# A two-model forward pass: the first slab behind each boundary gets a place of its own and is loaded and split in mid projection; the order of the post-norm's products and of the convolution's diagonals is changed

**Profiler page.** How to read it: one execution, slowest core, us unless ns; L and a number is a source line. 1 busy time by engine, 2 the same in 40 slices (tenths; PEclk the granted TensorE clock), 3 DMA queues, 4 the chain that set the end, 5 groups by cost and what they waited for, 6 DMA issues and landing times.

```text
span 2265.3 us, 43576 instructions
## 1 busy us (share of the span) xinstructions
PE 2183.9 (96%) x16332; PEld 2004.7 (88%) x16355; DVE 1517.3 (67%) x2444; ACT 1010.4 (45%) x1363; POOL 461.7 (20%) x492
## 2 busy tenths in 40 slices
PE   6999999999999979999999999999999999989999
PEld 5998779988899869799889987799889999869999
DVE  6874868847688577488578848788465545655653
ACT  4334555534455433455443345555353342444342
POOL 2220005500135240035212200055013200100330
PEclk9999999999999989999999999999999999899999
DMA  5555135555545543245555551355545555104554
GB/s 171 185 185 185 38 119 185 185 188 171 195 149 185 184 133 130 75 158 185 182 173 187 183 190 42 110 178 185 193 151 168 176 172 182 55 1 132 185 188 145
DMA packets 299894, 350.28 MB, mean 155 GB/s; under 512 B 7494, under 2 KB 254940, under 8 KB 299804
## 3 DMA queue, kind: packets, MB, share of 16 engines
q1 hardware_dynamic: 298082, 347.07, 46.9%
q10 hardware_dynamic: 1466, 1.80, 0.2%
q0 software_dynamic: 256, 0.17, 0.0%
HBM read 346.34 MB, written 2.68 MB: 154 GB/s over the span
## 4 chain that ended last, share of the span: by engine, by line
PE 87%; DVE 7%; ACT 3%; DMA 1%; issue 1%; SPq 0%; ACTq 0%; DVEq 0%
PE ps L1991 26%; PE ps L1993 25%; PE ps L1992 25%; DVE w_lo L1473 2%; PE ps L2326 2%; ACT w_hi L1097 1%; PE ps L2297 1%; PE ps L2273 1%; DVE res L1594 1%; PE ps L2284 1%; DVE scaled_out L1588 1%; DVE a_lo L1498 1%; PE ps L931 1%; DVE hstat L1531 1%; PE ps L2267 0%
## 5 line engine op out<-in xcount | busy, mean ns | idle before, releaser
L1473 DVE TENSOR_TENSOR w_lo<-raw,w_hi 128x2048 fp32r<-128x2048 f32 (+2 forms) x328 | 734.6, 2240 | 518.9 <-ACT w_hi L1097 518.8
L1991 PE MATMUL ps<-a_hi,w_hi 128*128 128x256 f32 (+1 forms) x3352 | 954.4, 285 | 15.1 <-DVE w_lo L1473 7.4
L1992 PE MATMUL ps<-a_lo,w_hi 128*128 128x256 f32 (+1 forms) x3352 | 949.4, 283 | 0.0
L1993 PE MATMUL ps<-a_hi,w_lo 128*128 128x256 f32 (+1 forms) x3352 | 949.2, 283 | 0.0
L1097 ACT CAST w_hi<-raw 128x2048 fp32r<-128x2048 f32 (+2 forms) x328 | 606.7, 1850 | 613.0 <-PE ps L1993 588.8
L1991 PEld LDWEIGHTS ps<-a_hi,w_hi 128*128 128x128 f32 x3352 | 636.0, 190 | 19.8 <-DVE w_lo L1473 14.4
L1993 PEld LDWEIGHTS ps<-a_hi,w_lo 128*128 128x128 f32 x3352 | 636.7, 190 | 0.0
L1992 PEld LDWEIGHTS ps<-a_lo,w_hi 128*128 128x128 f32 x3352 | 633.2, 189 | 0.1
L1919 POOL TENSOR_TENSOR hs<-sg,cv 128x256 f32<-128x256 f32 x88 | 65.3, 742 | 728.4 <-DVE cv L1756 728.4
L1926 POOL CAST hid_hi<-hs 128x256 f32 (+3 forms) x132 | 137.9, 1045 | 324.8 <-DVE hs L1802 310.6
L1993 PE MATMUL ps<-w_hi,hid_lo 128*128 128x512 f32 x480 | 189.6, 395 | 0.0
(11 more groups left out here) (279 smaller groups left out, 2473.0 us busy)
## 6 DMA issues: line engine op xcount, KB each, us to landing
raw<-in_ffn_w_in_dram SPq DMA_DIRECT2D x88, 1024.0 KB, 5.0
raw<-in_attn_w_qkv_dram SPq DMA_DIRECT2D x72, 1024.0 KB, 5.0
raw<-in_ffn_w_out_dram SPq DMA_DIRECT2D x32, 1024.0 KB, 5.1
raw<-in_ffn_w_gate_dram SPq DMA_DIRECT2D x22, 1024.0 KB, 5.3
raw<-in_ffn_w_up_dram SPq DMA_DIRECT2D x22, 1024.0 KB, 5.2
raw<-in_ffn_w_down_dram SPq DMA_DIRECT2D x16, 896.0 KB, 4.8
raw<-in_ffn_w_out_dram SPq DMA_DIRECT2D x16, 768.0 KB, 4.4
raw<-in_sc_w_in_dram SPq DMA_DIRECT2D x12, 1024.0 KB, 5.1
```

The source lines that it names most:

```text
L1473: dve.tensor_tensor(o, src, hi.bitcast(F32), ALU.subtract).then_inc(lo_ready, 1)
L1991: pe.matmul(o, wh, xh, start=start, stop=False)
L1992: pe.matmul(o, wh, xl, start=False, stop=False)
L1993: return pe.matmul(o, wl, xh, start=False, stop=stop)
```

**Timings so far.**

- median of 3 runs: 2271.16 us (2267.49 to 2273.51)
- the profiled execution's own time: 2267.12 us
- its span: 2265.3 us
- mean granted TensorE clock: 0.986
- TensorE matmul busy: 2183.9 us (96%)
- VectorE busy: 1517.3 us (67%)
- ScalarE busy: 1010.4 us (45%)
- GpSimd busy: 461.7 us (20%)
- longest TensorE wait for the residual (L2021 behind L1594): 8.5 us
- all such waits of L2021: 16.1 us, 8 times

**Reference program.**

```python
for i in range(DEPTH):                      # DEPTH = 4, kinds 0, 1, 2, 0
    kind, j = i % N_MIXERS, i // N_MIXERS
    a = rms_norm(h, mix_norm_pre[i])
    if kind == 0:   m = dilated_attention_mixer(a, positions, attn_w_qkv[j], attn_w_o[j])
    elif kind == 1: m = short_conv_mixer(a, sc_w_in[j], sc_w_conv[j], sc_w_out[j])
    else:           m = conformer_conv_mixer(a, cc_w_pw1[j], ...)     # 31 taps, depthwise
    h = h + rms_norm(m, mix_norm_post[i])
    f = conv_ffn(rms_norm(h, ffn_norm_pre[i]), ffn_w_in[i], ffn_w_conv[i], ffn_w_out[i])
    h = h + rms_norm(f, ffn_norm_post[i])
# rms_norm(x, g) = x * rsqrt(mean(x * x) + 1e-6) * g
```

**Change tried.** The first slab of a `FIRST_BY_K` projection behind a boundary no longer goes through the two ring buffers. It is loaded into `raw2` (over the activations, free by then) during `out` and split into `w2_by[kind]`. The ring then carries the second slab where the first was (`ph.off`). The post-norm multiplies each chunk by the gain first (`gain`) and applies the root together with the residual addition (`residual`), and the chunks go in the order 0, 1, 2, 3; the fourth stands inside the pre-norm. The first slab's matmuls take both products with `a_hi` before that with `a_lo`; there are 8 placeholder matmuls for 16. GpSimd's diagonals wait for the residual and are made in pieces of 8 taps. In the Conformer layer the second slab of `out` is split inside `cc_mid`.

```diff
+        ph.off = int(ph.ko and previous is None and count["post"] > 0)
-        s += ph.n * ph.spb
+        s += ph.n * ph.spb - ph.off
...
+        raw2 = put("raw2", [P, KD, SW], R_A)
+        w2_by = {kind: [put(f"w2_{part}_{kind}", [P, KD, SW], at + KD * SW * 4 * part, F32R) for part in range(2)]
+                 for kind, at in (("ffn_in", R_M), ("sc_ch", R_M), ("cc_in", R_M), ("qk", R_Q + 8704), ("swiglu", R_Q + 8704))}
...
+        def first_slab_from(ph):
+            return {"attention": 1, "cc_mid": 1, "sc_b": 3, "ffn_in": 6}[ph.prior.kind]
...  SyncE, out
                     for j in range(ph.spb):
                         load(0, j)
+                        if j == first_slab_from(ph):
+                            sp.wait_ge(tile_done, ph.base["t"])
+                            sp.dma_start(raw2[:], ph.nxt.src(0, 0)).then_inc(raw2_landed, 16)
...  ScalarE
+            def first_slab_hi(out):
+                act.wait_ge(raw2_landed, 16 * (out.base["post"] + 1))
+                act.wait_ge(hid_ready, out.base["hid"])
+                act.copy(w2_by[out.nxt.kind][0][:], raw2[:]).then_inc(hi2_ready, 1)
...  ScalarE, out
                     for j in range(1, ph.spb):
-                        split_hi(ph, 0, j)
+                        if j > 1 or ph.prior.kind != "cc_mid":
+                            split_hi(ph, 0, j)
+                        if j == first_slab_from(ph):
+                            first_slab_hi(ph)
                         if j == 2:
                             load_table(act, ACT.Sqrt)
-                    split_ahead(ph, 0, True)
                     square(0)
                     bias_of_root(0, 1)
-                    square(2)
-                    root(0, 2)
                     square(1)
-                    bias_of_root(1, 3)
+                    bias_of_root(1, 2)
+                    split_ahead(ph, 0, True)
+                    square(2)
+                    root(0, 3)
                     square(3)
                     root(1, 4)
...  VectorE
+            def first_slab_lo(out):
+                dve.wait_ge(hi2_ready, out.base["post"] + 1)
+                hi, lo = w2_by[out.nxt.kind]
+                dve.tensor_tensor(lo[:], raw2[:], hi[:].bitcast(F32), ALU.subtract).then_inc(lo2_ready, 1)
+            def gain(post, n):
+                dve.wait_ge(osq_ready, 4 * post + n + 1)
+                if n == 3:
+                    dve.wait_ge(h_ready, 4 * post + 1)
+                dve.tensor_tensor(gained[n % 3][:], out_chunk(n), g_row[:, (n // 2) * 512:(n // 2 + 1) * 512], ALU.mult
+                                  ).then_inc(out_gained, 1)
+            def residual(post, n):
+                dve.wait_ge(out_gained, 4 * post + n + 1)
+                dve.scalar_tensor_tensor(out=h_chunk(n), in0=gained[n % 3][:], scalar=orstd[:, n % 2:n % 2 + 1],
+                                         in1=h_chunk(n), op0=ALU.mult, op1=ALU.add).then_inc(h_ready, 1)
...  VectorE, pre-norm
-                        if k == 0 and n:
-                            dve.wait_ge(h_ready, 4 * B["post"])
+                        if k == 0 and n:
+                            gain(B["post"] - 1, 3)
+                        if k == 1 and n:
+                            residual(B["post"] - 1, 3)
...
-                    if n:
+                    if n and not ph.dense.off:
                         split_lo(ph.dense, 0, 1)
...  VectorE, post-norm
-                            weigh(0)
-                            weigh(2)
-                            residual(0, 1)
-                            residual(2, 2)
...
-                            weigh(1)
-                            residual(1, 3)
-                            weigh(3)
-                            residual(3, 4)
+                    gain(B["post"], 2)
+                    factor(0)
+                    residual(B["post"], 0)
+                    factor(1)
+                    residual(B["post"], 1)
+                    residual(B["post"], 2)
...  VectorE, out
+                        if j == first_slab_from(ph):
+                            first_slab_lo(ph)
+                    dve.wait_ge(gain_landed, 16 * (B["post"] + 1))
+                    gain(B["post"], 0)
+                    gain(B["post"], 1)
                     split_ahead(ph, 0, True)
...  VectorE, cc_mid, between the taps and the additions (ScalarE alike, before its drains)
+                    split_lo(ph.next, 0, 1)
...  GpSimd, cc_in
                     pool.wait_ge(tile_done, B["t"])
+                    pool.wait_ge(h_ready, 4 * B["post"])
                     for t in range(len(CC_PE)):
                         taps = ...
-                        pool.tensor_tensor(diag[:, t, :, :], fold ... [P, TAPS, HD] ...).then_inc(diag_ready, 1)
+                        for j0 in range(0, TAPS, 8):
+                            jn = min(8, TAPS - j0)
+                            op = pool.tensor_tensor(diag[:, t, j0:j0 + jn, :], fold ... [P, jn, HD] ...)
+                        op.then_inc(diag_ready, 1)
...  TensorE, first slab behind a boundary
-                            keep_on(7)
-                            pe.wait_ge(h_ready, h0 + 2)
+                            keep_on(5)
+                            pe.wait_ge(out_gained, h0 + 3)
+                            pe.wait_ge(h_ready, h0 + 1)
...
-                            keep_on(5)
-                            pe.wait_ge(h_ready, h0 + 3)
+                            keep_on(3)
+                            pe.wait_ge(h_ready, h0 + 2)
...
-                            keep_on(4)
-                            pe.wait_ge(h_ready, h0 + 4)
...
-                    slab_split(ph, 0, 0)
+                    if ph.off:
+                        wh, wl = w2_by[ph.kind]
+                        pe.wait_ge(lo2_ready, pre.base["post"])
...
                     for k in range(KD):
+                        pe.wait_ge(ahi_ready, KD * n + k + 1)
+                        for j in range(2):
+                            c = slice(j * P, (j + 1) * P)
+                            pe.matmul(ps[:, j, 0:w], wh[:, k, c], a_hi[:, k, 0:w], start=(k == 0), stop=False)
+                            pe.matmul(ps[:, j, 0:w], wl[:, k, c], a_hi[:, k, 0:w], start=False, stop=False)
                         pe.wait_ge(a_ready, KD * n + k + 1)
                         for j in range(2):
                             c = slice(j * P, (j + 1) * P)
-                            mm = mm3(ps[:, j, 0:w], w_hi[0][:, k, c], w_lo[0][:, k, c],
-                                     a_hi[:, k, 0:w], a_lo[:, k, 0:w], k == 0, k == KD - 1)
+                            mm = pe.matmul(ps[:, j, 0:w], wh[:, k, c], a_lo[:, k, 0:w], start=False, stop=(k == KD - 1))
...
-                        if tok and k + 4 < KD:
-                            turn_later(k + 4)
+                        if tok and 1 <= k < 5:
+                            if n and k == 1:
+                                pe.wait_ge(h_ready, h0 + 4)
+                            turn_later(k + 3)
```

More of the change, by code:

```diff
@@ L121, in __init__, with slab, slot @@
         self.gain, self.bias, self.scale, self.layer, self.no = gain, bias, scale, layer, no
-        self.s0, self.base, self.before, self.prev, self.nxt = 0, {}, None, None, None
+        self.s0, self.off, self.base, self.before, self.prev, self.nxt = 0, 0, {}, None, None, None
         self.ko = kind in FIRST_BY_K
+    def slab(self, j):
+        return self.s0 + j - self.off
+    def slot(self, j):
+        return self.slab(j) % 2
     def first_by_k(self, i):
@@ L346, in build @@
         g_row = put("g_row", [P, D], R_Q + 32 * D)
-        scaled_out = [put(f"scaled_out{j}", [P, 512], R_Q + 36 * D + 2 * j * D) for j in range(2)]
+        gained = [put(f"gained{j}", [P, 512], R_Q + at * D) for j, at in enumerate((36, 38, 28))]
         square_out = put("square_out", [P, 2, 512], R_Q + 40 * D)
@@ L496, in slot_free @@
                 return
+            if ph.off and isinstance(i, int) and (i, j) in ((0, 1), (1, 0)):
+                eng.wait_ge(tile_done, ph.base["t"] - 2 * j)
+                return
             if ph.kind == "out" and j >= 2:
@@ L1033, in load @@
                     if not first:
-                        sp.wait_ge(lo_ready, i * ph.spb + (ph.s0 + j - 1))
-                    sp.dma_start(slab_view(raw, ph, j, j % 2), src).then_inc(raw_landed[j % 2], 16)
+                        sp.wait_ge(lo_ready, i * ph.spb + (ph.slab(j) - 1))
+                    sp.dma_start(slab_view(raw, ph, j, ph.slot(j)), src).then_inc(raw_landed[ph.slot(j)], 16)
                 if ph.kind in ("z", "cc_in"):
@@ L1039, in _ @@
                         for j in range(ph.spb):
-                            load(i, j)
+                            if i or j >= ph.off:
+                                load(i, j)
                     continue
@@ L1055, in _ @@
                 lo = 0
+                if ph.off:
+                    load(0, 1)
+                    lo = 1
                 if ph.s0 == 0:
```

(30 more changed lines are left out.)

38 lines of the change are left out of this document (19 added, 19 removed).

**Outcome.** Change in run time: -1.1%.

The changed kernel takes 2246.07 us (median of 4 runs, 2244.42 to 2250.78) against 2272.34 us for the kernel before on the same chips (4 runs). The ratio is 0.9887, with a 95% interval of 0.987 to 0.9903: 26 us less. The profiled execution took 2244.87 us, its span is 2243.1 us, 22.2 us under the span before.

The account below looks back on a forecast made before the run. The prediction took TensorE, 96% busy, to bound the kernel. Gains of 15 us and 12.6 us less 4 us for the extra load made 24 us, so 2247 us, with a range of 2233 to 2262 us.

Parts of the forecast that it names:

- 15 us from the boundary into the Conformer projection: Boundary into the Conformer convolution, 29.4 us: holding GpSimd back until the residual is written takes 15 us off.
- 12.6 us from seven others: Seven ordinary boundaries: a shorter VectorE chain and the first two slabs split early gain 1.8 us each, 12.6 us.
- 4 us lost to the extra load: Mid projection: one more 1 MB load and split costs 0.5 us for each of eight, 4 us.
- its instructions still get in VectorE's way a little: Boundary into the Conformer convolution: GpSimd's instructions, cut into pieces, still hinder VectorE a little; no separate size given.
- an ordinary boundary as 13.3 us: Ordinary boundary, used for comparison: 619.35 to 632.69, 13.3 us, with the same two residual additions in 1.28 us.
- multiplying by the gain ahead of the root: Ordinary boundaries, where VectorE is the chain: takes two of four such passes off it, about 1.4 us.
- the wait for the second slab: Ordinary boundaries: having the first two slabs split removes the 0.73 us wait at 632.69.
- the moved split: Ordinary boundaries: the old order's second split moves before the last matmul, where it still costs something; no size given.
- The strongest way to the other side: Eight projections: extra load delays following slabs by its full 5.1 us, 41 against 28 gained, 2284 us; slower by over 0.3%: 0.05.

**Why the prediction was right, and where it was not.**

A boundary is the stretch from the last matmul of an output projection to the tile of the next projection's second slab; the kernel has eight. The forecast of 2247 us met 2246.07 us. It was a sum of three terms, 15 us from the boundary into the Conformer projection, 12.6 us from seven others, and 4 us lost to the extra load. That the sum came out within 1 us is in part luck: measured were 12.1 us, 13.4 us, and no loss of the kind forecast but 4.7 us given back in other places, with 1.4 us gained in a place that was not in the sum.

**The largest single cause is when, and in what lengths, GpSimd builds the convolution's diagonals.** That boundary fell from 29.4 to 17.3 us. With the diagonals' start and length alone put back as before, it took 28.3 us, 11.0 us more; with them held back but made in whole instructions, 25.0 us, so length is 7.7 us of it and the early start 3.3 us. With both put back the kernel took 2262.0 us, 16 us more, but 6 us of that lay at the eighth boundary and in unchanged code behind it, and three of VectorE's four residual passes took 3.3 to 3.9 us instead of 0.7 us. Changed alone in the kernel before, start and length gave 7.5 us at this boundary, so the worth of this step depends on the rest. The step was right. Its size was forecast as 15 us and is 12.1 us for the whole boundary, because the step "its instructions still get in VectorE's way a little" was set too low: four small operations of the pre-norm, 0.8 us undisturbed, take 4.2 us beside the pieces, 3.3 us more. With the diagonals held until those were done, the boundary fell by another 2.8 us. The forecast took an ordinary boundary as 13.3 us from its placeholders on; from the last matmul, as the other was measured, it is 13.8 us. The output projection behind the convolution took 1.4 us less, which the forecast did not have: 0.5 us is its second slab's split, moved into the convolution, and the rest is 3.4 us at half rate that only the trace before has there.

In these traces a VectorE pass beside GpSimd's diagonals was held up if it read two tensors from SBUF, even with one element per partition (4.12 us for a pair of 128x1 passes beside GpSimd instructions of 3.6 us, 2.03 us beside those of 1.1 us, 0.35 us alone), or if it was the `tensor_scalar` from SBUF to SBUF (6.24, 2.12 and 0.48 us for a pair). The product with a PSUM operand kept its 0.47 us, the one-input statistics pass its 0.7 us. The Trainium skill, on its page "SBUF — State Buffer", section "Who interferes with whom", says that the read and write port pair that VectorE shares with GpSimd is an exclusive lock, held for a whole instruction, that an instruction with two SBUF inputs contends for it with a GpSimd instruction that reads SBUF, and that `tensor_scalar` can contend in a two-port mode. The traces here agree, by the numbers just given.

**The second cause is the first slab's own place.** The seven other boundaries gave 13.4 us together, where 12.6 us were forecast. The total was near, but its parts were the wrong way round, and the clock had a share in it: 5.9 us of the 13.4 us lie at the first two boundaries, which spent 6.8 us each at half rate before and 3.4 us each after, and the forecast had no term for that. The forecast put 1.4 us of each boundary to multiplying by the gain ahead of the root, and 0.73 us to the wait for the second slab, less something for the moved split, 1.8 us in all. With the slab back in the ring (the two buffers through which all other slabs pass) and the new norm order kept, the two clean boundaries (behind the Conformer and the last attention layer, where the clock was full in every trace) took 13.9 us, no less than the 13.8 us before, and the kernel 2265.2 us. With the slab in its own place and the old norm order, they took 12.4 us, against 12.2 us with both, and the kernel took 2254.2 us. So the step that failed is "multiplying by the gain ahead of the root takes two of four such passes off it, about 1.4 us". Two passes of 0.7 us did leave the chain, but the squares that they need now run ahead of the split on ScalarE, so that split, and VectorE's half of it, start later: 2.2 us ahead of the last matmul of the output projection for 3.1 us before. With the slab in the ring VectorE also waits 0.55 us for ScalarE ahead of its first product, where it waited for nothing before. At the clean boundaries these cancel: 1.4 us against 0.9 and 0.55 us.

What the order is worth depends on the slab's place. In the ring it gained nothing in the time (2265.2 us with it against 2261.7 us without, both with the new diagonals, their intervals overlapping); with the slab in its own place it made it faster, by 8.1 us between the medians (2246.1 us against 2254.2 us) and by about 5 us between the ratios to the kernel before. One reason is the late landing: at the boundary behind the short convolution the extra 1 MB transfer stands in front of the next slab's, whose split ScalarE then reaches before the data, waiting 3.8 us for it. In the old order the four squares wait behind that split; in the new one two of them stand ahead of it. That boundary took 15.7 us in the old order and 13.5 us in the new; by the timelines about half of the difference is this, and half is 3.4 us at half rate that only the old order had there. At the second, sixth and eighth boundary the clock differed likewise, so what the order itself is worth there is open.

**The third term, 4 us for the load in mid projection, was not there as forecast.** The projections that carry it last 60.67 us, before and after. The price shows in two other places. One is that late landing: the boundary behind the short convolution, where the load stands in the last slab of the projection, takes 13.5 us, and its two like 12.2 us; with the slab in the ring all three take 13.9 us. The other lies just behind the boundary: with the slab in its own place the stretches behind the fifth and the sixth boundary are 0.45 to 0.5 us longer, lost at the third and the fourth slab in the first 12 us. So of the 1.6 us that the fifth boundary gained, 0.5 us were given back. The strongest way to the other side, the full 5.1 us exposed at each of eight, did not occur at any.

What stays open: the boundary sums give 25.5 us and the convolution's output projection 1.4 us, while the profiled spans differ by 22.2 us. (The medians differ by 26.3 us, as the profiled execution of the kernel before lay 5.2 us under its median and that of the kernel after 1.2 us.) Of the 4.7 us between, 1.2 us lie ahead of the first boundary, about 1 us in the stretches between, and 2.5 us behind the eighth boundary, whose unchanged code took between 597.4 and 603.9 us in the eight traces, at mean granted clocks of 0.98 to 0.96. The lengths follow the clock: the shortest has 28 us at half rate, those of 600 to 601 us have 38 to 41 us, and those of 604 us 48 to 51 us. Why the kernels differ there was not found. Nor was the worth of the new order of the first slab's matmuls and of the fewer placeholders measured apart from the order of the norm.

**What to carry to other kernels.**

Before GpSimd is given long work, look for VectorE passes with two SBUF tensors, or `tensor_scalar` passes from SBUF to SBUF, in the same stretch, however small they are: each can wait for one whole GpSimd instruction. Move the work to where no such pass lies on the chain, and cut it into pieces as short as the delay that can be borne. If one transfer and split stand behind a serial chain, taking them ahead of it is worth what TensorE waits behind the chain; check what the extra transfer delays, and put the chain's own work ahead of the operation that may now wait for data.

**What the runs showed of the hardware.**

- A small VectorE pass is not spared beside GpSimd. Two passes of one element per partition took 0.35 us alone, 2.03 us beside GpSimd instructions of 1.1 us, and 4.12 us beside those of 3.6 us.
- It can cost more than it seems at the boundary: with the diagonals held but whole, the boundary grew by 7.7 us, of which 6.2 us are these four small passes.
- TensorE's clock followed the waits. In an idle stretch of 8.5 us at the boundary into the Conformer projection it fell to 1.2 GHz and stayed there for the 17.1 us from 820.6; with no wait there over 2 us it kept 2.4 GHz. Short waits did not always leave it alone: at the first boundary of the changed kernel it fell within a wait of 1.9 us, and for 3.4 us. The same code at the eighth boundary ran at full clock in 19.2 us in one trace and with 6.8 us at half rate in 21.2 us in another. Behind that boundary, where nothing was changed, the mean granted clock was 0.98 in the trace before (597.4 us) and 0.96 in that with the diagonals held but whole (603.9 us).
